# GpSimd takes the inverse square roots of a projection stage and a first attention quarter, whose side work is put in another order

## The chip, the cores and the metric

One Trainium2 chip, all 8 of its cores, one program on each. A core has five engines with a queue each: TensorE (PE, with its weight loads as PEld), VectorE (DVE), ScalarE (ACT), GpSimd (POOL) and SyncE (SP). The cores don't exchange data. Each has one batch of the two and 2048 of its 8192 rows as its own. The metric is the device time of the slowest core in microseconds.

## The reference

One encoder layer. Mixer: a modulated LayerNorm, one projection to q (8 heads), k and v (2 heads each) and a GLU pair of 512 channels; attention over all 8192 rows, beside a convolution branch; both normalised per 64 columns, concatenated, projected, added and normalised. Then a gated MLP with a convolution of width 3. Cut to what the change touches:

```python
u = adaln_modulate(x, shift1, scale1)            # LayerNorm, then *(1 + scale) + shift
q, k, v, glu = jnp.split(u @ w_in[l], split_cols, axis=-1)
q = apply_axial_rope(rms_norm(q.reshape(b, s, N_HEADS, HEAD_DIM), q_norm_g[l]), rope)
k = apply_axial_rope(rms_norm(k.reshape(b, s, N_KV_HEADS, HEAD_DIM), k_norm_g[l]), rope)
attn = rms_norm(gqa_attention(q, k, v), attn_out_g[l])
h = depthwise_conv(a * jax.nn.sigmoid(g), conv_dw_w[l], conv_dw_b[l])    # width 31
h = jax.nn.silu(layer_norm(h, conv_ln_g[l], conv_ln_b[l])) @ w_conv_pw2[l]
h = rms_norm(h.reshape(b, s, CONV_GROUPS, CONV_GROUP_DIM), conv_out_g[l])
```

Every `layer_norm`, `adaln_modulate` and `rms_norm` needs the inverse square root of a variance or mean square plus 1e-6.

## The kernel before

**Projection stage (0 to 368.5 us).** 17 positions p: 16 blocks of 512 rows and, as position 14 (`HALO`), 32 edge rows. All need k and v; the own blocks 1, 5, 9 and 13 (`OWNPOS`) also q and GLU, whose units are handed out over the positions that follow (`QS`, `GS`). At position p each engine works on several blocks:

- SP loads x for p+2 (`load_x`, L760, waits until block p is normalised) and then the rope tables for p+1 (`load_rope`, L770). SP's queue is in order. For an own block, `load_rope` first waits until the last q unit of the previous own block has gone through POOL's product with the sine table (L780), and the next x load is queued behind it.
- DVE takes `stats(p+2)` (L1508, L1513), the gain products and sums of squares of the rope units (L1557, L1583), `uT_evac(p+1)` (L1527), `offset(p+2)` (L1525), the cosine products (L1576), the scaled outputs (L1593) and the GLU (L1622).
- ACT evacuates the transposed rows of p+1 (`st_evac`, L2099: banks 0 to 2 of 4, two columns of 128 x 512 each; `uT_evac` on DVE has the fourth), squares k or q (L2131), copies v (L2117), takes the inverse roots by `rsqrt` (L2077: an activation Ln at L2078, its own wait, an activation Exp at L2080), normalises p+2 (L2097) and does the tanh of the GLU (L2155).
- POOL does two sine products (L927) and an add (L933) per rope unit and issues 16 DMAs (L754) after the rope units of a position that follows one with GLU units (`shuffle`, L736).
- PE transposes, projects k, v, q and GLU (L1066, L1081, L1093, L1107, L1133).

At the end `stage_end` (L634) makes POOL, DVE and SP drain and wait for all others, POOL only after the last of its and SP's shuffle DMAs have landed. Only then POOL loads the late modulation weights (`load_wl`).

**First quarter of attention (368.5 to 755.4 us).** Attention is 1024 items G of 16 query blocks (`qb`) by 64 key tiles. PE's `att(G)` (L1177) makes the scores of G+2 (L1174) and the value products of G (L1187); ACT's exp of both heads of G+2 (L2202, 128 x 1024) is in between; two pairs of score banks and four probability buffers bound how far they run apart. A query block ends in DVE's `att_norm` (L1693 to L1702), and the values of the next block wait for it (L1696). In the first 256 items, side work fills the gaps: five chunks of the convolution branch, the two halo rows of attention, four late modulation vectors, 30 weight folds on POOL (L975 to L981). The table `first_quarter()` (L83) gives each piece an item: "A" convolution matmuls, "st" statistics, "crs" their inverse root, "zn" the LayerNorm products (`conv_zn`, L1744), "th" tanh (L2247), "zT" and "pw" transpose and projection, "r2" the inverse root of the output norm, "cT" the last transposes. Every engine walks the table inside its own loop of items. POOL does not: it does its folds in a row.

**Three later quarters (755.4 to 1813.5 us)** add the output projection and the MLP as fillers, after the values of each item, **and a tail** follows. Their inverse roots stay where they are.

## Time and profile before

| | |
|---|---|
| median of 3 runs | 1994.08 us (1991.93 to 1999.51) |
| the profiled execution | 1993.3 us |
| its span, slowest core (core 1) | 1991.6 us |
| spans of the 8 cores | 1962.8 to 1991.6 us |
| PE, DVE, ACT, POOL busy | 82%, 56%, 73%, 19% |

The span is from the first instruction to the last on the slowest core; 1.7 us lie around it. Busy shares are means over stages with different limits, so each stage is read by itself. "Idle before, releaser" is the time in which an engine stood still just before an instruction and what ended it. The TensorE clock has two levels, 1.2 and 2.4 GHz; the profile gives the granted share of 2.4.

### The profile page before, as it was taken

To read this page: it belongs to the slowest core of one execution; us is meant where nothing else is said; L and a number is where in the kernel's file an instruction comes from. 1 tells how busy PE (TensorE), PEld (TensorE's weight loads), DVE (VectorE), ACT (ScalarE), POOL (GpSimd) and SP (SyncE) were. 2 spreads that over 40 slices of the span, in tenths; PEclk is the share of its full clock that TensorE was granted. 3 is DMA by queue.
4 is the path that set the end of the run, shared out by engine and by line. 5 is a ranking of instruction groups with operands and counts; after the bars stand their busy time and mean duration, and the time that the engine had idled before them with its cause. 6 is when DMAs were issued, how large, how long until landed. Compare 5 with 4: busy or idle time off the path is not lost.

```text
span 1991.6 us, 47350 instructions; the slowest of 8 cores (1962.8 to 1991.6 us)
## 1 busy us (share of the span) xinstructions
PE 1642.3 (82%) x16774; PEld 841.6 (42%) x16774; DVE 1123.9 (56%) x1974; ACT 1453.4 (73%) x1727; POOL 383.7 (19%) x328
## 2 busy tenths in 40 slices
PE   1575775888787778998999998988999898898797
PEld 1554553555444443543334433333433333343343
DVE  2577666245546634356674526666453766645784
ACT  1787776668877797778878876888887788884350
POOL 2255655102633401100000110000011000001141
PEclk9787887689888778789999998999999999999899
DMA  9934421199677421531123442222344212135761
GB/s 214 230 106 154 154 68 64 34 157 140 110 160 165 138 81 46 190 128 60 59 70 102 131 157 73 61 60 59 107 160 134 81 59 60 59 124 169 233 221 43
DMA packets 124821, 230.05 MB, mean 116 GB/s; under 512 B 18160, under 2 KB 64016, under 8 KB 123572
## 3 DMA queue, kind: packets, MB, share of 16 engines
q1 hardware_dynamic: 104292, 180.31, 29.0%
q0 software_dynamic: 20304, 46.71, 12.6%
q8 instruction: 144, 2.36, 0.5%
q14 instruction: 81, 0.66, 0.1%
HBM read 230.64 MB, written 34.09 MB: 133 GB/s over the span
## 4 chain that ended last, share of the span: by engine, by line
PE 58%; DVE 15%; ACT 8%; issue 7%; DMA 5%; POOL 3%; SPq 2%; DVEq 1%; POOLq 0%; ACTq 0%
PE ps L1187 14%; PE ps L1416 13%; PE ps L1174 13%; PE ps L1432 5%; ACT arena L2202 4%; DMA arena<-x_rot 3%; PE ps L1374 2%; PE ps L1448 2%; DMA arena<-w_ada_p 2%; PE ps L1233 1%; PE ps L1133 1%; DVE arena L1978 1%; ACT arena L2097 1%; DVE arena L1974 1%; POOL arena L754 1%
## 5 line engine op out<-in xcount | busy, mean ns | idle before, releaser
L2202 ACT ACTIVATE arena<-ps 128x1024 bf16<-128x1024 f32 x1024 | 1029.6, 1027 | 244.2 <-PE ps L1174 205.4
L1174 PE MATMUL ps<-arena 64*128 64x512 bf16 x2048 | 429.4, 414 | 66.2 <-ACT arena L2202 63.6
L1187 PE MATMUL ps<-arena 128*128 128x65 bf16 x8192 | 457.0, 201 | 25.5 <-DVE arena L1696 22.9
L1187 PEld LDWEIGHTS ps<-arena 128*128 128x128 bf16 x8192 | 328.1, 101 | 287.0 <-issue 286.7
L1416 PE MATMUL ps<-arena 128*128 128x512 bf16 x1408 | 376.8, 387 | 35.9 <-DVE arena L1980 19.2
L1174 PEld LDWEIGHTS ps<-arena 64*128 64x128 bf16 x2048 | 103.3, 94 | 390.8 <-issue 373.2
L997 POOL DMA_DIRECT2D x_s<-arena x17 | 9.8, 578 | 954.8 <-DVE arena L1906 954.8
L1416 PEld LDWEIGHTS ps<-arena 128*128 128x128 bf16 x1408 | 113.9, 99 | 123.7 <-issue 50.4
L1432 PE MATMUL ps<-arena 128*128 128x512 bf16 x528 | 148.4, 388 | 15.9 <-DVE arena L1882 9.8
L1978 DVE SCALAR_TENSOR_TENSOR arena<-ps,arena 128x511 f32<-128x511 f32 x176 | 131.7, 748 | 20.5 <-ACT arena L2336 5.2
L1980 DVE SCALAR_TENSOR_TENSOR arena<-ps,arena 128x510 f32<-128x510 f32 x176 | 131.7, 748 | 19.7 <-DVE arena L1978 1.8
L2078 ACT ACTIVATE arena<-arena 128x8 f32<-128x8 f32 (+5 forms) x127 | 37.4, 295 | 109.6 <-DVE arena L1513 38.8
L1973 DVE COPY arena<-ps 128x2 f32<-128x2 f32 x132 | 20.9, 159 | 156.6 <-PE ps L1416 151.2
L1974 DVE TENSOR_SCALAR arena<-ps,arena 128x512 f32<-128x512 f32 x132 | 105.8, 802 | 0.0
L1508 DVE BATCH_NORM_STATS2 arena<-arena 128x6 f32<-128x512 f32 x130 | 79.3, 677 | 46.3 <-DMA arena<-x_rot 46.2
L927 POOL TENSOR_TENSOR arena<-arena 128x256 f32<-128x256 f32 (+1 forms) x66 | 61.0, 944 | 177.4 <-DVE arena L1557 174.8
L1374 PE MATMUL ps<-arena 128*128 128x512 bf16 (+1 forms) x272 | 82.1, 400 | 14.8 <-DVE arena L1980 5.5
L2019 DVE SCALAR_TENSOR_TENSOR arena<-arena,ps 128x512 f32<-128x512 f32 x32 | 22.0, 686 | 123.0 <-PE ps L1432 108.5
L1066 PE MATMUL ps<-arena 128*128 128x128 bf16 (+1 forms) x520 | 48.4, 267 | 48.7 <-ACT arena L2097 34.5
L2097 ACT ACTIVATE arena<-arena 128x1024 bf16<-128x1024 f32 (+1 forms) x65 | 75.4, 1230 | 1.2 <-DVE arena L1525 0.7
L981 POOL TENSOR_TENSOR arena<-arena 128x1024 bf16<-128x1024 f32 x22 | 54.6, 2492 | 90.0 <-DMA wdn_s<-arena 72.4
L2107 ACT ACTIVATE arena<-ps,arena 128x512 bf16<-128x512 bf16 (+1 forms) x102 | 67.8, 769 | 5.5 <-PE ps L1066 5.5
(149 smaller groups left out, 1939.9 us busy)
## 6 DMA issues: line engine op xcount, KB each, us to landing
arena<-wup_s SPq DMA_DIRECT2D x220, 256.0 KB, 2.7
arena<-wdn_s SPq DMA_DIRECT2D x154, 256.0 KB, 3.5
arena<-x_rot SPq DMA_DIRECT2D x32, 1024.0 KB, 11.5
wup_s<-w_up_p POOLq DMA_DIRECT2D x4, 2816.0 KB, 29.4
arena<-w_dn_p SPq DMA_DIRECT2D x22, 512.0 KB, 4.3
arena<-w_ada_p POOLq DMA_DIRECT2D x8, 1024.0 KB, 11.2
arena<-x_rot SPq DMA_DIRECT2D x16, 512.0 KB
x_s<-arena POOLq DMA_DIRECT2D x16, 512.0 KB, 4.6
```

The costliest lines, as they stand in the source:

```text
L1174: mm = e.matmul(ps[:, 2 * (G % 2) + kv, :], lhsT=kT[hp, kt * 128:(kt + 1) * 128], rhs=qT[hp, qb, :], start=True, stop=True)
L1187: mm = e.matmul(ps[:, 4 + kv, j * 65:(j + 1) * 65], lhsT=P[G % NP][:, kv, j * 128:(j + 1) * 128], rhs=Vx[:, kt, kv, :], start=(kt == 0 and ...
L1374: mm = e.matmul(ps[:n, bank(u), :], lhsT=lt, rhs=wo[:, k, hf * 512:(hf + 1) * 512], start=(first and k == ks[0]), stop=(final and k == ks[1]))
L1416: mm = e.matmul(ps[:, bank(u), :], lhsT=ring[i % NRING][:, kc * 128:(kc + 1) * 128], rhs=u2T[:, kc, :], start=(kc == 0), stop=(kc == 7))
L1432: mm = e.matmul(ps[:, bank(u), :], lhsT=GT[:, cc, t * 128:(t + 1) * 128], rhs=ring[r % NRING][:, (cc % 2) * 512:(cc % 2) * 512 + 512], sta ...
L1508: mine(e.bn_stats(out=st6[:n, t, hf, :], in_=xs[p % 2][:n, t, hf * 512:(hf + 1) * 512]))
L1974: mine(e.tensor_scalar(out=a, in0=pp, scalar1=w2, scalar2=vcol(V_FB + ch), op0=ALU.mult, op1=ALU.add))
L1978: mine(e.scalar_tensor_tensor(out=a[:, 1:512], in0=pp[:, 0:511], scalar=w1, in1=a[:, 1:512], op0=ALU.mult, op1=ALU.add))
L1980: e.scalar_tensor_tensor(out=a[:, 2:512], in0=pp[:, 0:510], scalar=w0, in1=a[:, 2:512], op0=ALU.mult, op1=ALU.add).then_inc(S(bank_sem(u)), 1)
L2097: e.activation(out=xn[b][:n, t, :], in_=xs[b][:n, t, :], func=AF.Identity, scale=rstd[b][:n, t:t + 1], bias=nmr[b][:n, t:t + 1]).then_inc( ...
L2107: ev = e.activation(out=uT(p)[:, kc, :n], in_=psb(TBANK[kp])[:, kk * 512:kk * 512 + n], func=AF.Identity, scale=mcol(M_SC1P + kc), bias=mc ...
L2202: e.activation(out=P[G % NP], in_=ps[:, 2 * (G % 2):2 * (G % 2) + 2, :], func=AF.Exp, scale=0.125).then_inc(S("exp_rdy"), 1)
```

## The change

Inverse square roots of the projection stage, the convolution branch, the halo rows and the first three query blocks go to POOL: `root` is a tensor_scalar (times scale, plus 1e-6), a wait for itself, and a tensor_tensor with the operation pow, whose second operand is a broadcast column of -0.5. In the projection stage these are 17 + 33 roots of 128 x 4 and 128 x 8 (or 32 rows), later 14 more. `uT_evac` is gone from DVE: ACT evacuates all four banks, the fourth ahead of its squares. `stage_end` is split: POOL no longer waits for the shuffles (SP and PE do), issues the first two modulation loads before its drain, and DVE waits for PE, ACT and POOL alone. `conv_zn` is done per row group, two items apart. POOL now walks the table too, with a fold every 6 items. At the first item of a query block PE does its fillers before the values.

```diff
+    put(22, "norm")
+    put(26, "rs")
+    for h in range(8):
+        put(25 + 6 * h, "M", h)
+        b = 26 + 42 * c if c < 4 else 200
...
-            zT, gap, r2, cT = b + 42, 5, b + 64, b + 70
+            stats, rs, zn, th, zT, gap, r2, cT = b + 32, b + 35, b + 36, b + 38, b + 45, 5, b + 68, b + 72
...
-        put(zn, "zn", c)
         for t in range(conv_nt(c)):
-            put(th + t, "th", c, t)
-            put(th + t + 1, "z", c, t)
+            put(zn + 2 * t, "zn", c, t)
+            put(th + 2 * t, "th", c, t)
+            put(th + 2 * t + 2, "z", c, t)
...
+    for qb in range(3):
+        put(64 * qb + 67, "ars", qb)
+    for i in range(30):
+        put(74 + 6 * i, "fold", i)
...
-        def stage_end(e, me, k):
-            e.drain().then_inc(S("stage_" + me), 1)
+        def stage_wait(e, others):
+            for other in others:
+                e.wait_ge(S("stage_" + other), 1)
...
         def prog_pool(e):
+            def root(ap_in, ap_out, expo, scale):
+                e.tensor_scalar(out=ap_out, in0=ap_in, scalar1=scale, scalar2=EPS, op0=ALU.mult, op1=ALU.add).then_inc(S("pool_self"), 1)
+                own_n[0] += 1
+                e.wait_ge(S("pool_self"), own_n[0])
+                return e.tensor_tensor(out=ap_out, in0=ap_out, in1=expo, op=ALU.pow)
...
                 tt.then_inc(S("rp_t2"), 1)
+                rope_rs(r)
                 e.wait_ge(S("rp_t2"), r + 1)
                 e.wait_ge(S("rp_t1"), r + 1)
                 e.tensor_tensor(out=r_t1[b][:n], in0=r_t1[b][:n], in1=r_t2[:n], op=ALU.add).then_inc(S("rp_add"), 1)
+            st_rstd(0)
+            st_rstd(1)
             for p in range(NPOS):
+                if p + 2 < NPOS:
+                    st_rstd(p + 2)
...
-            for b in range(2):
-                e.wait_ge(S(f"h_mv{b}"), HMV[NGP][b])
-            for v in G_SP:
-                e.wait_ge(S(f"h_sp{v}"), 256)
-            e.wait_ge(S("hx_mv"), 16 * 32)
-            stage_end(e, "pool", 1)
+            e.wait_ge(S("xn_a"), NRM[NPOS - 1])
             load_wl(0)
             load_wl(1)
+            e.drain().then_inc(S("stage_pool"), 1)
+            stage_wait(e, ("pe", "dve", "act"))
...
             for s in range(256):
-                att(s)
-                next(first)
+                ahead(s)
+                if s > 0 and s % NKT == 0:
+                    next(first)
+                    values(s)
+                else:
+                    values(s)
+                    next(first)
...
             for s in range(768):
-                att(256 + s)
+                ahead(256 + s)
+                if s % NKT:
+                    values(256 + s)
                 while done < PLAN[s]:
                     filler(done)
                     done += 1
+                if s % NKT == 0:
+                    values(256 + s)
...
-            st_evac(0, (0, 1, 2))
+            st_evac(0, (0, 1, 2, 3))
             for p in range(NPOS):
                 if p + 1 < NPOS:
-                    st_evac(p + 1, (0, 1, 2))
+                    st_evac(p + 1, (0, 1, 2, 3))
```

POOL's queue in the projection stage before, from the sine products of a q unit at position 11 to those of the q unit at position 12, for which SP waits (L927 sine product, L933 add, L754 shuffle):

```order
L927 TENSOR_TENSOR arena<-arena 128x16x16 x2
L933 TENSOR_TENSOR arena<-arena 128x512
L754 DMA arena<-arena 32x2x128 x16
L927 TENSOR_TENSOR arena<-arena 128x16x16 x2
L933 TENSOR_TENSOR arena<-arena 128x512
L927 TENSOR_TENSOR arena<-arena 128x16x16 x2
```

The same place now (L972 sine product, L979 add, L752 shuffle; L903 and L906 are the two halves of a root):

```order
L972 TENSOR_TENSOR arena<-arena 128x16x16 x2
L903 TENSOR_SCALAR arena<-arena 128x8
L906 TENSOR_TENSOR arena<-arena 128x8
L979 TENSOR_TENSOR arena<-arena 128x512
L752 DMA arena<-arena 32x2x128 x16
L903 TENSOR_SCALAR arena<-arena 32x1
L906 TENSOR_TENSOR arena<-arena 32x1
L972 TENSOR_TENSOR arena<-arena 128x16x16 x2
L903 TENSOR_SCALAR arena<-arena 128x8
L906 TENSOR_TENSOR arena<-arena 128x8
L979 TENSOR_TENSOR arena<-arena 128x512
L972 TENSOR_TENSOR arena<-arena 128x16x16 x2
```

Three roots stand between: of the q unit, of the statistics of block 14 (32 x 1), and of the k unit.

ACT's queue in the projection stage before, over one position with GLU units (L2097 normalises, L2078 and L2080 are a root, L2155 tanh, L2143 and L2145 evacuate k and q, L2107 evacuates the transposed rows, L2131 squares, L2117 copies v):

```order
L2097 ACTIVATE arena<-arena 128x1024 x4
L2078 ACTIVATE arena<-arena 128x8
L2080 ACTIVATE arena<-arena 128x8
L2155 ACTIVATE arena<-ps 128x512 x2
L2145 ACTIVATE arena<-ps 128x512
L2107 ACTIVATE arena<-ps,arena 128x512 x6
L2131 ACTIVATE arena<-ps 128x512
L2117 ACTIVATE arena<-ps 128x8x64
L2078 ACTIVATE arena<-arena 128x4
L2080 ACTIVATE arena<-arena 128x4
L2143 ACTIVATE arena<-ps 128x512
L2131 ACTIVATE arena<-ps 128x512
```

The same stretch now (L2154 normalises, L2207 tanh, L2195 and L2197 evacuate k and q, L2164 transposed rows, L2188 squares, L2174 v):

```order
L2154 ACTIVATE arena<-arena 128x1024 x4
L2207 ACTIVATE arena<-ps 128x512 x2
L2197 ACTIVATE arena<-ps 128x512
L2164 ACTIVATE arena<-ps,arena 128x512 x8
L2188 ACTIVATE arena<-ps 128x512
L2174 ACTIVATE arena<-ps 128x8x64
L2195 ACTIVATE arena<-ps 128x512
L2188 ACTIVATE arena<-ps 128x512
```

The roots are gone, and eight instead of six evacuations stand ahead of the square.

PE's queue before, where the second quarter begins (L1174 scores, L1187 values, L1352 the first filler):

```order
L1174 MATMUL ps<-arena 128x512 x2
L1187 MATMUL ps<-arena 128x65 x8
L1352 MATMUL ps<-arena 128x128 x4
L1174 MATMUL ps<-arena 128x512 x2
L1187 MATMUL ps<-arena 128x65 x8
```

And now (L1240 scores, L1255 values, L1424 the filler):

```order
L1240 MATMUL ps<-arena 128x512 x2
L1424 MATMUL ps<-arena 128x128 x4
L1255 MATMUL ps<-arena 128x65 x8
L1240 MATMUL ps<-arena 128x512 x2
L1255 MATMUL ps<-arena 128x65 x8
```

The filler has moved ahead of the first values of the query block.

## Rows read from the trace of the kernel before

**Rows 1.** Engines' busy us (x instructions), PE clock, DMA share, GB/s, by stretch

```profile
0.00:368.50 368.50, 219.45 (x2256) 165.90 (x2256) 226.59 (x443) 238.45 (x386) 169.19 (x206) 0.83 0.51 134
368.50:755.40 386.90, 311.90 (x3910) 189.26 (x3908) 183.07 (x228) 308.46 (x357) 107.60 (x51) 0.81 0.62 127
755.40:1813.50 1058.10, 964.18 (x9938) 421.10 (x9936) 589.06 (x1097) 853.42 (x912) 69.76 (x38) 0.95 0.30 96
```

**Rows 2.** Who waited for whom on SP's queue: total us, times, longest

```profile
SPq L780 <- DVE arena L1576: 53.5, 3, 18.0
```

**Rows 3.** POOL in order of time, 262 to 288 us: start, us, instruction [idle before]

```profile
264.69 1.42 POOL L927 TENSOR_TENSOR arena<-arena 128x256 f32<-128x256 f32 x2 [10.56 <-DVE arena L1557]
268.16 1.59 POOL L933 TENSOR_TENSOR arena<-arena 128x512 f32<-128x512 f32 x1 [2.05 <-DVE arena L1576]
...
273.54 8.53 POOL L754 DMA_DIRECT2D arena<-arena  x16
282.09 2.03 POOL L927 TENSOR_TENSOR arena<-arena 128x256 f32<-128x256 f32 x2
...
285.79 2.07 POOL L927 TENSOR_TENSOR arena<-arena 128x256 f32<-128x256 f32 x2 [0.20 <-POOL arena L933]
```

**Rows 4.** DVE in order of time: the statistics that follow the blocked x load

```profile
299.74 2.47 DVE L1508 BATCH_NORM_STATS2 arena<-arena 128x6 f32<-128x512 f32 x4 [1.47 <-DMA arena<-x_rot]
```

**Rows 5.** ACT in order of time, 229 to 318 us, four rows

```profile
229.25 1.28 ACT L2078 ACT_TABLE_LOAD   x1 [4.68 <-DVE arena L1513]
...
232.81 4.63 ACT L2097 ACTIVATE arena<-arena 128x1024 bf16<-128x1024 f32 x4 [0.21 <-issue]
...
253.73 1.28 ACT L2155 ACT_TABLE_LOAD   x1
...
317.70 4.63 ACT L2097 ACTIVATE arena<-arena 128x1024 bf16<-128x1024 f32 x4
```

**Rows 6.** POOL's last shuffle, in order of time

```profile
311.71 8.54 POOL L754 DMA_DIRECT2D arena<-arena  x16
```

**Rows 7.** ACT's groups, projection stage: busy us, mean ns | idle before <-releaser

```profile
L2107 ACT ACTIVATE arena<-ps,arena 128x512 bf16<-128x512 bf16 (+1 forms) x102 | 67.8, 769 | 5.5 <-PE ps L1066 5.5
L2155 ACT ACT_TABLE_LOAD x9 | 11.5, 1283 | 1.2 <-PE ps L1133 0.7 <-issue 0.4
L2078 ACT ACT_TABLE_LOAD x8 | 10.3, 1283 | 17.6 <-DVE arena L1513 17.5
```

**Rows 8.** POOL's smallest instruction on the page of groups

```profile
L434 POOL MEMSET const-float32-0.0<- 128x1 f32 x1 | 0.1, 98 | 0.5 <-issue 0.5
```

**Rows 9.** ACT's groups, first quarter

```profile
L2078 ACT ACT_TABLE_LOAD x7 | 9.0, 1283 | 0.1
L2247 ACT ACT_TABLE_LOAD x6 | 7.7, 1283 | 10.6 <-DVE arena L1751 10.6
L2078 ACT ACTIVATE arena<-arena 128x4 f32<-128x4 f32 (+5 forms) x14 | 4.4, 314 | 1.3 <-DVE arena L1777 1.3
L2080 ACT ACTIVATE arena<-arena 128x4 f32<-128x4 f32 (+5 forms) x14 | 3.0, 213 | 1.3
```

**Rows 10.** PE in order of time, first quarter: scores that waited for ACT

```profile
433.63 0.39 PE L1174 MATMUL ps<-arena 64*128 64x512 bf16 x2 [1.62 <-ACT arena L2202]
...
668.78 0.61 PE L1174 MATMUL ps<-arena 64*128 64x512 bf16 x2 [4.44 <-ACT arena L2202]
...
748.89 0.39 PE L1174 MATMUL ps<-arena 64*128 64x512 bf16 x2 [2.13 <-ACT arena L2202]
```

**Rows 11.** PE, the first late modulation matmuls, in order of time

```profile
413.32 3.46 PE L1309 MATMUL ps<-arena 128*128 128x512 bf16 x8 [5.25 <-DMA arena<-w_ada_p]
```

**Rows 12.** Waits of the later quarters: total us, times, longest; a filler's matmul

```profile
PE ps L1187 <- DVE arena L1696: 19.4, 12, 3.0
...
L1416 PE MATMUL ps<-arena 128*128 128x512 bf16 x1408 | 376.8, 387 | 35.9 <-DVE arena L1980 19.2
```

**Rows 13.** POOL's first fold on the wdn weights: it waited for its load

```profile
550.92 5.11 POOL L981 TENSOR_TENSOR arena<-arena 128x1024 bf16<-128x1024 f32 x2 [17.57 <-DMA arena<-w_dn_p]
```

More of the change, by code:

```diff
@@ L1175, in qk, with ahead, values @@
                 mm.then_inc(S("pe_qk"), 1)
-            def att(G):
-                qb, kt = divmod(G, NKT)
+            def ahead(G):
                 if G + 2 < NITEM:
                     qk(G + 2)
+            def values(G):
+                qb, kt = divmod(G, NKT)
                 if kt == 0:
@@ L1639, in prog_dve @@
             e.wait_ge(S("mod1_rdy"), 1)
-            uT_evac(0)
             no = [0]
@@ L2448 @@
     vcommon[:, V_EPS] = EPS
+    vcommon[:, V_NH] = -0.5
     ws = np.zeros((4, 32, 16, 9, 4), f32)
```

179 lines of the change are left out of this document (87 added, 92 removed).

## The prediction

> **What bounds the kernel now.** I read the busy time by stretch first [rows 1]. In the later quarters PE is busy 964 of 1058 us at a granted clock of 0.95: PE bounds them. In the first quarter PE has 312 and ACT 308 of 387 us, at clock 0.81: neither is full, so what costs there is each time that one of them stands still and the other follows. In the projection stage nobody is full. There the waits of SP's queue tell why [rows 2]: three times, 53.5 us in all, the rope load of an own block waits, and the x load stands behind it. The order of time shows what it waits for [rows 3]. At position 12 of the projection POOL issues its 16 shuffle DMAs for 8.5 us, from 273.54 to 282.09, only then does the sine product of k, the add and the sine product of q, which ends at 287.86. The x load that follows is awaited by DVE until 299.74 [rows 4]. So POOL's own instructions between 262 and 288 us are in the chain, in a stretch in which the busy table gives POOL 169 of 368 us [rows 1]. That is the first thing to see: the engine that takes the new work is light on average and the last one at the place.
>
> **What happens per root.** A root on POOL is two instructions with its own semaphore between; that gap is 0.2 us in [rows 3]. The trace before has no pow and nothing of 8 columns on POOL. From below: two instructions like the memset of one column, 0.1 us each [rows 8], make R = 0.4 us. From above: two like the add of 128 x 512, 1.59 us each [rows 3], make R = 3.4 us. The tensor_scalar is a plain operation and small, so I give it the memset's 0.1; pow is not plain, and I give it the 0.71 us of one sine product of 128 x 256 (1.42 for two [rows 3]). R = 1.0 us.
>
> By the Trainium skill (GPSIMD Engine Reference, Performance versus the Vector engine) a two-input elementwise instruction on this engine takes about 2.6 cycles per element with a fixed dispatch. The sine product agrees (0.71 us for 256 columns); carried over to pow on 8 columns the rule would put R near the lower end, 0.4, and that is the first rival below.
>
> **Projection stage.** ACT loses its roots with 17 table loads of 1.28 us [rows 7] and gains 34 evacuations of 0.77 us [rows 7]. They are not a sum for the path; I follow one round of four positions. Gains upstream: at position 9 the normalisation starts at 232.81 behind a table load at 229.25 and a root [rows 5]; with R = 1.0 on an idle POOL it can start about 231.2, 1.6 us earlier. At position 10 the tanh stands behind a table load at 253.73 [rows 5]: 1.3 us. Together -2.9. The two extra evacuations stand ahead of the squares, which makes the gain product of k some 1 us later; at position 10 POOL is inside its shuffle then, and that hides it. Without that cover it would be 1 us per round.
>
> Costs, in POOL's queue of [rows 3]: the root of the statistics starts when DVE has them, 1.3 us ahead of 264.69 where POOL was idle; the root of the k unit falls into the 2.05 us that the add at 268.16 waited for DVE's cosine product, which itself no longer stands behind ACT's root. At R = 1.0 that add ends 1.0 us earlier than before. Three more roots (q unit, block 14, k unit of position 12) lie wholly in the chain: 3 x (1.0 + 0.2) = +3.6. So a round costs +3.6 - 1.0 - 2.9 = -0.3, and there are three: -1. The last shuffle ends at 320.25 (311.71 + 8.54 [rows 6]), after the statistics of block 16 were ready; ACT took that root itself and normalised at 317.70 [rows 5]. Now the root comes at 321.3 and the normalisation about 321.6; the tanh that stands behind it is late by +2.2. At the halo's GLU, where ACT is awaited, one table load goes: -1.3 [rows 7]. Sum at R = 1.0: -0.1, so 0. At R = 0.4 the three roots cost 1.8 and the add gains 1.6: -2.7 a round, -8 in all. At R = 3.4 the three cost 10.8 and the add ends 3.7 late: +11.6 a round, +38 in all. DVE's uT_evac, 1 us per position, is hidden: DVE waits there.
>
> **First quarter.** Removed from ACT: 13 table loads, 16.7 us; 28 small activations, 7.4 us; and 10.6 us in which ACT waited at the tanh for DVE's LayerNorm products [rows 9], since these are now spread two items apart. What that gives is not 34.7 us but what PE waited: right behind these instructions PE's scores waited for ACT 16 times of over 0.6 us, 30.7 us in all, the first at 433.63, the longest 4.44 us at 668.78, the last at 748.89 [rows 10]. The rest was covered by the items that run ahead. The tanh activations themselves stay, so I take 80% of it: -25. The first late modulation matmuls waited 5.25 us for w_ada [rows 11]; that load is now issued at the end of the projection stage and not behind the shuffles: -5. With fewer stops the granted clock should rise from 0.81 towards the 0.95 of the quarters without such stops [rows 1]; fully it would take 312 x (1 - 0.81/0.95) = 46 us off PE's busy time, but not off the path; I take a tenth: -5. Sum -35, bounds -18 (half of the waits, nothing of the clock, w_ada 3) and -51 (all of the waits, w_ada, a third of the clock's 46).
>
> By the Trainium skill (ScalarE: Activation LUTs, What ACT_TABLE_LOAD costs) every switch of sets is 1.28 us of load plus about 1.38 us of drain. The load agrees with [rows 9]; the drain does not show: the loads at 253.73 and in the group of seven start with at most 0.1 us of idle before them [rows 5, 9]. By the page the 13 loads would be worth 34.6 us instead of 16.7, by the rows 16.7.
>
> **Added waits there.** POOL's roots of the convolution stand between folds. A root at "crs" has three items, some 4 us, until "zn"; behind it in DVE's queue stand all evacuations, and behind those PE's banks. It is on time if the fold ahead of it is. The fold that read w_dn first waited 17.6 us for its load [rows 13]; with a fold every six items (9 us) SP has the next buffer loaded before. If that cover is gone, see below.
>
> **Later quarters.** PE waited 12 times, 19.4 us, for DVE to free the values' banks [rows 12]. Fillers now come first. By the plan 7 of the 12 starts of a query block have one (5 have none); one filler is two matmuls, by the row of 0.387 us each, which overlap, about 0.45 us, and one start has three: 6 x 0.45 + 1.3 = -4. Bounds 0 and -8.
>
> **Sum.** 0 - 35 - 4 = -39. The profiled execution took 1993.3 us (span 1991.6 and 1.7 around it), 0.8 below the median shown: 1993.3 - 39 = 1954.3, I say 1954.
>
> **Rivals.**
> - *Roots near the lower bound.* R = 0.4 (projection -8), nearly all of PE's waits and twice the clock's share (-45): 1993.3 - 8 - 45 - 4 = 1936. For it: eight columns are few. Against: pow is nowhere in this trace. Chance 0.22.
> - *Dear roots.* R = 2.7: the three cost 8.7 and the add is 2.4 late, +8.2 a round, +27 in all with positions 14 to 16: 1981. Chance 0.13.
> - *Slower: pow lengthens POOL's chain past everything gained.* Place: POOL between two x loads, [rows 3]. From R = 3.4 the stage costs the 39 us that the rest gains; at R = 5 the three roots cost 15.6 and the add is 6.9 late, +59 for three rounds, +63 with the end: 2017. For it: the chain is there and five roots a round stand in it. Against: nothing on POOL of this width takes over 1.6 us. Chance 0.11.
> - *The roots wait behind folds.* The first quarter's gain goes again: DVE waits at "zn" for POOL, which waits for a weight load, eight times some 4 us: -35 + 32: 1990. For it: waits like 17.6 us [rows 13]. Against: the pace of six items. Chance 0.08.
> - The forecast, 1942 to 1968: 0.46.
>
> **How the numbers follow.** The range leaves out the slower rival and the edge of the fold rival, 0.1 each side at most: from 1924 (R = 0.4, first quarter -51, later -8, which is 1926) to 1988. The forecast's own range is 1942 to 1968. What a measurement of this kernel can tell from no change is about 0.5%, 10 us. Faster by more: 0.46 + 0.22 + 0.12 (most of dear roots) = 0.80. Within: 0.01 + 0.08 + 0.01 = 0.10. Slower: 0.10.
>
> **What would show it.** Right: a root of 1.0 us on POOL from the start of its first half to the start of what follows; the x loads of blocks 7, 11 and 15 within 2 us of 140, 214 and 288; no table load before 755 us but the first; the first quarter in about 352 us at a clock above 0.84; PE's waits on ACT behind tanh under 6 us; no 5 us wait at the first modulation matmuls. Wrong: roots over 2 us, which show as rounds of over 80 us between blocked x loads; DVE idle at the LayerNorm products with POOL as releaser; or a first quarter in which PE's waits have moved to DVE's evacuations.

## The result: slower by 1.5%; the projection stage grew by more than the kernel did

The changed kernel is slower: the ratio of its time to that of the kernel before, run by run on the same chip, is 1.0147 with a 95% interval of 1.0096 to 1.0199. The medians of four runs each are 2048.7 and 1995.8 us; the profiled execution of the changed kernel took 2028.4 us (span 2026.4, core 4). In some executions of any kernel here the cores of a die run at a lower granted clock and take some per cent longer; all ratios leave these out, two of the changed kernel's four runs among them, so its ratio rests on 2028.4 and 2017.0 us, and 2048.7 is too high a median to set beside 1995.8. The forecast was 1954 us.

A stage is not equally long on all cores, so from here on a stage is the mean of the eight cores of one profiled execution. It ends on each core with the first score matmul, with DVE's reciprocal of query block 3, and with that of block 15.

| mean of 8 cores, us | before | changed | forecast |
|---|---|---|---|
| projection stage | 362.3 | 397.9 | +0 |
| first quarter | 381.1 | 376.3 | -35 |
| three later quarters | 1063.0 | 1060.3 | -4 |
| from there to the end | 171.8 | 171.2 | 0 |
| PE's waits in the first quarter | 67.4 | 70.7 | |
| granted clock, first quarter | 0.828 | 0.834 | |

PE's waits are those that something ended; idle time that the profile puts down to nothing is left out.

The three stretches of the slowest core, which answer to [rows 1] (PE, PEld, DVE, ACT and POOL busy, then the clock):

```profile
0.00:403.20 403.20, 225.36 (x2238) 161.63 (x2256) 218.89 (x409) 216.67 (x303) 252.28 (x308) 0.82 0.48 122
403.20:791.50 388.30, 306.97 (x3892) 186.43 (x3912) 195.01 (x229) 285.97 (x316) 145.11 (x78) 0.81 0.60 120
791.50:1854.10 1062.60, 955.04 (x9791) 422.39 (x9958) 594.31 (x1102) 854.82 (x914) 70.97 (x40) 0.95 0.31 98
```

ACT has indeed lost 22 us in each of the first two stages, and POOL has gained 83 in the first and 38 in the second. The time did not follow ACT. What a root costs is in POOL's groups, shapes kept apart (L903 is the first half of a root, L906 the pow; count, busy us and mean ns, idle before):

```profile
L906 POOL TENSOR_TENSOR arena<-arena 128x8 f32<-128x8 f32 x35 | 58.2, 1663 | 5.5 <-POOL arena L903 0.4
L906 POOL TENSOR_TENSOR arena<-arena 128x32 f32<-128x32 f32 x4 | 22.2, 5555 | 0.6
L906 POOL TENSOR_TENSOR arena<-arena 128x4 f32<-128x4 f32 x20 | 20.4, 1021 | 3.0 <-POOL arena L903 0.2
L903 POOL TENSOR_SCALAR arena<-arena 128x4 f32<-128x4 f32 x20 | 3.9, 197 | 124.5 <-DVE arena L1589 103.8 <-DVE arena L1800 20.3
L906 POOL TENSOR_TENSOR arena<-arena 1x16 f32<-1x16 f32 x1 | 2.9, 2883 | 0.1
```

From 4 to 8 to 32 columns pow takes 1.02, 1.66 and 5.56 us: some 0.38 us and 0.16 us for each column. The row of one partition lies on the same line (0.38 + 16 x 0.16 = 2.9), so it is columns that cost and not elements. With its first half and what lies between, a root is 2.0 us at 8 columns (the median of 35; the mean is 2.2, as some first halves are slower) and 1.4 at 4, where the forecast took 1.0 for all.

**Where the round grows.** POOL in order of time from its shuffle at position 10 on (start, us, instruction), beside [rows 3]:

```profile
258.65 8.58 POOL L752 DMA_DIRECT2D arena<-arena  x16
267.30 0.19 POOL L903 TENSOR_SCALAR arena<-arena 128x4 f32<-128x4 f32 x1
267.64 1.03 POOL L906 TENSOR_TENSOR arena<-arena 128x4 f32<-128x4 f32 x1
268.65 1.93 POOL L972 TENSOR_TENSOR arena<-arena 128x256 f32<-128x256 f32 x2
270.67 0.52 POOL L903 TENSOR_SCALAR arena<-arena 128x8 f32<-128x8 f32 x1
271.34 1.63 POOL L906 TENSOR_TENSOR arena<-arena 128x8 f32<-128x8 f32 x1
272.94 1.26 POOL L979 TENSOR_TENSOR arena<-arena 128x512 f32<-128x512 f32 x1
```

DVE and ACT at the same place (L1589 ends the statistics, L1601 is `offset`, L2154 normalises):

```profile
259.73 0.42 DVE L1589 BATCH_NORM_AGGREGATE arena<-arena 128x2 f32<-128x12 f32 x4 [0.17 <-DVE arena L1584]
...
268.84 0.55 DVE L1601 SCALAR_TENSOR_TENSOR arena<-arena 128x4 f32<-128x4 f32 x1 [6.29 <-POOL arena L906]
...
269.54 4.63 ACT L2154 ACTIVATE arena<-arena 128x1024 bf16<-128x1024 f32 x4 [6.13 <-DVE arena L1601]
```

The statistics are ready at 260.15. Their root stands in POOL's queue behind the 16 shuffle DMAs and comes out at 268.67. DVE stands still for 6.29 us with the products of the rope units queued behind, and ACT waits with it. Before, ACT did this root itself. Between 100 and 355 us on core 4 DVE waits this way six times, 37.5 us in all. SP's queue waits longer for the last own q unit, too, 68.1 us for the 53.5 of [rows 2]:

```profile
SPq L778 <- DVE arena L1641: 68.1, 3, 22.8
```

**Where the first quarter's gain went.** Who PE waited for between 403.2 and 791.5 us (total us, times, longest; L1240 scores, the others side work):

```profile
PE ps L1240 <- ACT arena L2247: 24.3, 56, 5.4
PE ps L1333 <- DVE arena L1846: 17.1, 4, 6.0
PE ps L1312 <- DVE arena L1828: 10.1, 3, 7.3
PE ps L1301 <- DVE arena L1789: 8.0, 5, 3.2
PE ps L1377 <- DVE arena L1859: 7.0, 1, 7.0
```

Before, on its slowest core, the scores waited 46.5 us for ACT, and the same four kinds of side work together some 11 us, 5.2 of them for w_ada [rows 11]; now they wait 42 for DVE alone. The waits of the scores for ACT, some of which [rows 10] show, fell by 22 us as meant. At least as much came back behind DVE. The means of the eight cores say the same: PE's waits for ACT fell from 53.5 to 33.0 us, those for DVE rose from 10.1 to 37.2. One place shows a part of it: the root of a chunk's output norm is 32 columns wide. POOL, DVE and PE there:

```profile
544.40 0.22 POOL L903 TENSOR_SCALAR arena<-arena 128x32 f32<-128x32 f32 x1
544.77 5.45 POOL L906 TENSOR_TENSOR arena<-arena 128x32 f32<-128x32 f32 x1
...
550.33 5.41 DVE L1846 TENSOR_TENSOR arena<-arena 128x512 bf16<-128x512 f32 x4 [10.87 <-POOL arena L906]
...
553.34 0.58 PE L1333 MATMUL ps<-arena 128*128 128x128 bf16 x4 [6.01 <-DVE arena L1846]
```

DVE's scaled output stands one item behind the root; it waits 10.87 us (for some 5 us POOL is still in its folds, then come 5.8 us of root), and PE's transposes of that output wait 6.01 us.

### The profile page after: what moved, and what is told of

Its sections match the earlier page's. It is cut to its first block, busy times and chain, and to the rows that moved or that the text cites. A ratio compares the mean times of both kernels' runs of the same rounds, so it can differ in the third digit from the quotient of the medians.

```text
span 2026.4 us, 47112 instructions; the slowest of 8 cores (1994.7 to 2026.4 us)
## 1 busy us (share of the span) xinstructions
PE 1631.7 (81%) x16556; PEld 834.8 (41%) x16774; DVE 1128.3 (56%) x1940; ACT 1409.4 (70%) x1604; POOL 504.4 (25%) x456
## 4 chain that ended last, share of the span: by engine, by line
PE 49%; DVE 17%; DMA 10%; issue 9%; POOL 8%; ACT 4%; POOLq 1%; DVEq 1%; SPq 0%; ACTq 0%
PE ps L1488 13%; PE ps L1255 12%; PE ps L1240 11%; PE ps L1504 4%; DMA wdn_s<-arena 3%; DMA arena<-x_rot 3%; POOL arena L752 2%; ACT arena L2247 2%; PE ps L1446 2%; PE ps L1520 2%; DMA arena<-w_ada_p 2%; POOL arena L906 2%; DVE arena L2040 1%; POOLq L1007 1%; DVE arena L2036 1%
## 5 line engine op out<-in xcount | busy, mean ns | idle before, releaser
L1255 PE MATMUL ps<-arena 128*128 128x65 bf16 x8192 | 457.1, 201 | 18.9 <-DVE arena L1759 15.7
L1240 PE MATMUL ps<-arena 64*128 64x512 bf16 x2048 | 430.9, 416 | 47.8 <-ACT arena L2247 43.1
L1255 PEld LDWEIGHTS ps<-arena 128*128 128x128 bf16 x8192 | 328.4, 101 | 281.7 <-issue 281.5
L1488 PE MATMUL ps<-arena 128*128 128x512 bf16 x1304 | 358.6, 387 | 42.5 <-DVE arena L2042 19.2
L1240 PEld LDWEIGHTS ps<-arena 64*128 64x128 bf16 x2048 | 103.0, 94 | 370.4 <-issue 352.1
L1504 PE MATMUL ps<-arena 128*128 128x512 bf16 x484 | 140.1, 389 | 17.6 <-DVE arena L1944 9.5
L2154 ACT ACTIVATE arena<-arena 128x1024 bf16<-128x1024 f32 (+1 forms) x65 | 75.4, 1229 | 105.7 <-DVE arena L1601 105.7
L906 POOL TENSOR_TENSOR arena<-arena 128x8 f32<-128x8 f32 (+3 forms) x64 | 107.3, 1677 | 9.8 <-POOL arena L903 0.6
L1199 PE MATMUL ps<-arena 128*128 128x512 bf16 (+1 forms) x320 | 72.9, 389 | 39.1 <-DVE arena L1622 35.5
L2164 ACT ACTIVATE arena<-ps,arena 128x512 bf16<-128x512 bf16 (+1 forms) x136 | 90.6, 765 | 16.0 <-PE ps L1132 16.0
L1446 PE MATMUL ps<-arena 128*128 128x512 bf16 (+1 forms) x242 | 75.4, 398 | 18.6 <-DVE arena L2042 6.0
```

What stands on the lines that cost most here:

```text
L906: return e.tensor_tensor(out=ap_out, in0=ap_out, in1=expo, op=ALU.pow)
L1240: mm = e.matmul(ps[:, 2 * (G % 2) + kv, :], lhsT=kT[hp, kt * 128:(kt + 1) * 128], rhs=qT[hp, qb, :], start=True, stop=True)
L1255: mm = e.matmul(ps[:, 4 + kv, j * 65:(j + 1) * 65], lhsT=P[G % NP][:, kv, j * 128:(j + 1) * 128], rhs=Vx[:, kt, kv, :], start=(kt == 0 and ...
L1446: mm = e.matmul(ps[:n, bank(u), :], lhsT=lt, rhs=wo[:, k, hf * 512:(hf + 1) * 512], start=(first and k == ks[0]), stop=(final and k == ks[1]))
L1488: mm = e.matmul(ps[:, bank(u), :], lhsT=ring[i % NRING][:, kc * 128:(kc + 1) * 128], rhs=u2T[:, kc, :], start=(kc == 0), stop=(kc == 7))
L1504: mm = e.matmul(ps[:, bank(u), :], lhsT=GT[:, cc, t * 128:(t + 1) * 128], rhs=ring[r % NRING][:, (cc % 2) * 512:(cc % 2) * 512 + 512], sta ...
```

## Experiments

Stages are means over the eight cores of one profiled execution, ratios are to the kernel before on the same chip. All start from the changed kernel except where a base is named.

| kernel | projection | first quarter | later | ratio (95%) |
|---|---|---|---|---|
| multiplication for every pow | 366.4 | 354.8 | 1062.6 | 0.991 (0.989 to 0.994) |
| ... in the projection stage alone | 368.6 | 377.0 | 1060.4 | 0.999 (0.996 to 1.001) |
| ... in the first quarter alone | 398.9 | 360.6 | 1061.0 | 1.006 (1.003 to 1.009) |
| statistics' roots on ACT | 376.3 | 376.4 | 1062.6 | 1.006 (1.003 to 1.009) |
| rope roots on ACT | 373.6 | 376.5 | 1061.0 | 1.004 (1.002 to 1.007) |
| statistics' root ahead of the shuffle | 388.3 | 375.5 | 1060.7 | 1.010 (1.008 to 1.011) |
| fourth bank on DVE | 390.3 | 374.0 | 1063.6 | 1.012 (1.011 to 1.014) |
| statistics' roots on ACT and fourth bank on DVE | 370.6 | 374.1 | 1061.4 | 1.006 (1.002 to 1.010) |
| projection stage as before | 364.8 | 383.4 | 1062.4 | 0.997 (0.992 to 1.002) |
| that, and the first quarter's roots on ACT | 364.9 | 379.8 | 1060.3 | 0.997 (0.994 to 0.999) |
| output three items later | 398.1 | 379.1 | 1059.4 | none |
| both: projection as before, output later | | | | 0.999 (0.996 to 1.002) |
| projection as before, wide root split by row groups | 360.0 | 366.2 | 1059.7 | 0.993 (0.990 to 0.995) |
| that again | 362.7 | 364.9 | 1061.0 | 0.994 (0.991 to 0.996) |
| that, with POOL's drain first | 363.4 | 372.5 | 1060.6 | 0.994 (0.992 to 0.997) |

The projection stage as before took 360.0 to 364.9 us in the five kernels that have it so, the changed one 397.9 to 398.9 in three. So a difference of some 5 us between two rows is at the edge of what one profile can tell.

### What pow costs by its duration

```diff
-                return e.tensor_tensor(out=ap_out, in0=ap_out, in1=expo, op=ALU.pow)
+                return e.tensor_tensor(out=ap_out, in0=ap_out, in1=expo, op=ALU.mult)
```

> The changed kernel with pow replaced by a multiplication in every root on POOL (the second half of a root; so all normalisations get wrong factors and the output is not the reference's). Queue places, waits and instruction counts stay. Stages are read as means over the eight cores: before, the projection stage ends at 362 us, the first quarter takes 381 and the later ones 1063; changed, 398, 376 and 1060. Theory A (place): the projection stage is long because the root of the statistics stands in POOL's queue behind the 16 shuffle DMAs (8.6 us), so DVE's offset and ACT's normalisation wait 6 us once in each pair of positions. Then a cheap second half saves only some 1.5 us for each root in the chain, the wait for the shuffle stays, and the stage ends at 380 to 392. Theory B (duration): the 1.65 us of pow on 8 columns in POOL's chain are the cause; then the stage ends at 362 to 368. First quarter: if the 5.6 us of pow on 32 columns hold DVE's and with it PE's evacuations up, it falls to 350 to 362; if it is POOL's folds ahead of the roots in the queue, it stays at 370 to 378.

This kernel leaves the inverse root out, so it serves for its time alone. The same instructions stand in the same queue places, with a second half of 0.23 us at 8 columns:

```profile
L906 POOL TENSOR_TENSOR arena<-arena 128x8 f32<-128x8 f32 x35 | 8.2, 234 | 5.5 <-POOL arena L903 0.4
L906 POOL TENSOR_TENSOR arena<-arena 128x32 f32<-128x32 f32 x4 | 1.5, 364 | 0.6
```

The projection stage ends at 366.4, the first quarter takes 354.8, and the kernel is 0.9% faster than the one before. That is theory B for the stage, and the duration for the quarter too. Theory A, place alone, falls: 31.5 of 35.6 us go with the duration. DVE's wait at the offset, 100 to 355 us on core 4, shows what place does without duration:

```profile
DVE arena L1601 <- POOL arena L906: 17.7, 6, 6.4
```

The changed kernel had 37.5 us there. So 17.7 us of waiting behind the shuffle stayed, and the stage was 4 us longer than before: such a wait need not be on the path. But here the scores work on other numbers, which could change the clock, so the edit was then made in one stage at a time.

> The changed kernel with pow replaced by a multiplication in the 14 roots of the first quarter alone (convolution, halo rows, query blocks; these normalisations get wrong factors). The projection stage and with it q, k and v are as in the changed kernel, so the scores of the first quarter work on the same numbers. If the duration of pow is what holds the first quarter (theory D), it takes 352 to 360 us as in the run with all of pow replaced (355), and the projection stage stays at 396 to 400. If that run was short because its scores were made of other numbers, or because its projection stage was short (theory G), the first quarter stays at 370 to 378.

> The changed kernel with pow replaced by a multiplication in the 50 roots of the projection stage alone (LayerNorm and rope units get wrong factors, so q and k are other numbers); in the first quarter pow stays. Theory B (duration): the projection stage ends at 364 to 368, and by theory D the first quarter stays at 372 to 380. By theory G (other numbers in the scores, or a short projection stage, are what shortens the quarter) the first quarter falls to 352 to 362.

The first gives 398.9 and 360.6: with the same q, k and v the quarter is 15.7 us shorter, a little outside the 352 to 360 that was expected. The second gives 368.6, just above its 364 to 368 and 29.3 less than the changed kernel, and leaves the quarter at 377.0. So each stage answers to its own pow, and theory G falls. In the second kernel the projection stage, too, works on other numbers, and its granted clock is 0.87 for the changed kernel's 0.84 (mean of 8 cores). But the kernel with the rope roots on ACT, which is below and whose numbers are the right ones, has 0.87 there as well, so that clock needs no other numbers. The two single edits give 45 us together, the one in both stages 53; the 8 us between them stay open, and part of them lies within the scatter of single profiles.

### Which roots of the projection stage

> The changed kernel with the roots of the LayerNorm statistics (17, 4 columns) of the projection stage back on ACT as Ln and Exp, where they stood before; the 33 roots of the rope units stay on POOL with pow. Theory A (place, the root of the statistics behind the shuffle): most of the 36 us go, the stage ends at 364 to 376 although 33 pow of 1.65 us stay. Theory B (duration of pow): the rope roots are the larger part, and the stage ends at 388 to 396. First quarter and later ones as in the changed kernel (376 and 1060 within 4).

376.3: between A's 364 to 376 and B's 388 to 396, at A's edge.

> The changed kernel with the 33 roots of the rope units back on ACT; the 17 roots of the statistics stay on POOL (1.4 us each, one of two behind the shuffle DMAs), and ACT evacuates four banks. If the place of the statistics' roots behind the shuffle is a cost by itself, the stage stays at 380 to 388 (changed 398, before 362; with the statistics' roots on ACT and the rope roots on POOL it was 376). If the rope roots in POOL's chain are what makes the shuffle and the root behind it late, it ends at 368 to 376.

373.6: the second case. Without the rope roots, the statistics' roots cost much less than expected from the place, and DVE waits less for them (L1600 is `offset` here; core 4, 100 to 355 us, the changed kernel's row was 37.5 us):

```profile
DVE arena L1600 <- POOL arena L906: 12.8, 6, 6.9
```

> The changed kernel with the roots of the statistics on ACT and the fourth bank on DVE, so that only the 33 rope roots with pow on POOL are left of the change in the projection stage. With the fourth bank on ACT the stage ended at 376. If the evacuations cost by themselves, it ends at 368 to 372; if they cost only where ACT's lateness meets POOL's root of the statistics, at 374 to 378. What is above 362 is then the price of the rope roots: 33 of 2.0 us, 66 us of POOL's time.

370.6, the first case. So the rope roots alone cost about 8 us, and the evacuations about 6 beside them (376.3 less 370.6).

The period between every second shuffle of POOL tells what one round of four positions costs (second to fourth, mean of 8 cores): before 72.9 us, rope roots alone 76.3, statistics' roots and evacuations 74.3, all together 83.6, all with a cheap pow 73.2. So the parts are not additive: 3.4 and 1.4 apart, 10.7 together. The fourth bank is not what makes the difference: with both kinds of root on POOL and that bank on DVE (the kernel under "The fourth bank") the round is 83.3 us. What I read from this is that the rope roots alone delay only what stands behind them, and the statistics' roots are alone short enough to fit; together each makes the other late, since POOL's chain runs into the shuffle and the shuffle into the next statistics. No run takes this apart further.

### Is it the place behind the shuffle?

```diff
                     st_rstd(p + 2)
+                if 2 <= p <= SPSH + 1:
+                    for k in GS[p - 2]:
+                        shuffle(e, *k)
                 for r in range(NRU):
                     if RPOS[r] == p:
                         rope_pool(r)
-                if 1 <= p <= SPSH:
-                    for k in GS[p - 1]:
-                        shuffle(e, *k)
```

> The changed kernel with one move in POOL's queue: the shuffle DMAs of a position are issued after the next root of the statistics and not ahead of it. No instruction is added or removed. Theory A (place): DVE's offset no longer waits 6 us for POOL in every pair of positions; the stage ends at 370 to 380. It keeps the pow on the path, so it is some us above the run with these roots on ACT. Theory B (duration): the stage stays at 393 to 400. Against A: POOL may now wait for DVE's statistics with the shuffle behind it, which gives some of it back.

388.3, between the two ranges. DVE's waits in the same window, 100 to 355 us on core 4 (L1601 `offset`, L1658 the scaled output of a rope unit, behind POOL's add L979), first of the changed kernel:

```profile
DVE arena L1601 <- POOL arena L906: 37.5, 6, 8.7
DVE arena L1658 <- POOL arena L979: 18.5, 12, 1.8
```

and of this one:

```profile
DVE arena L1658 <- POOL arena L979: 54.1, 12, 9.9
DVE arena L1601 <- POOL arena L906: 1.7, 1, 1.7
```

The wait at the offset is gone and stands at the add, 55.8 us in both together for 56.0 in the changed kernel. The round stays at 83.7 us (83.6). The order chooses who waits, POOL's queue is full either way; the 9.6 us that did go lie outside these rounds, and no run says where they come from.

### The fourth bank

> The changed kernel with the fourth bank of transposed rows evacuated by DVE again (in its former place), all roots as in the changed kernel. Theory A (place of the root of the statistics): the stage stays within 5 us of 398, since ACT stands 6 us ahead of the normalisation in any case. Theory C (the two extra evacuations of 0.77 us ahead of ACT's squares delay the gain products of k and with them POOL's chain by some 1 us in each of 16 positions): the stage ends at 380 to 388.

390.3, between theory A's 393 to 403 and theory C's 380 to 388, so 7.6 us for the fourth bank. The times of POOL's shuffles tell where they are (mean of 8 cores): the first starts 2.6 us earlier than in the changed kernel (125.1 for 127.7), the last 4.9 earlier (333.4 for 338.3), and the stage ends 7.6 earlier. So the rounds between hold 2.3 of it, under 1 us a round, and the two ends the rest. The forecast had all of it at nothing, hidden by POOL's shuffle.

### The first quarter by itself

> The changed kernel with the projection stage as it was before (all 50 roots on ACT, the fourth bank on DVE); the split end of the stage, the new table with its roots on POOL and the order of fillers stay. Stages as means over the cores. If the two halves of the change don't touch each other, the projection stage ends at 360 to 364 us (before 362), the first quarter takes 374 to 378 (changed 376, before 381) and the later ones 1060: 8 us faster than before in all, ratio 0.996. Rival: the first quarter gained nothing because the projection stage left PE's clock or the loads in another state; then it comes out below 370.

364.8, 383.4, 1062.4, and a ratio of 0.997 whose interval takes in no change. That is as expected in the ratio, but the quarter is 5 us above its range. The same quarter after a longer projection stage took 374 to 377 in seven kernels. The cores of this one profile tell them apart: cores 0 to 3 took 370 to 378 us, 374.8 in the mean and as expected, cores 4 to 7 took 385 to 398 at a granted clock of 0.81 for 0.83. This execution (2004.7 us) is also the longest of the nine behind the ratio, whose median is 1991.7. So 383.4 is too high for this quarter.

> As the run before this one, with the roots of the first quarter back on ACT too (Ln and Exp, 13 table loads), at the places that the new table gives them. So what is left of the change is the spread table, the folds between items, the split stage end and fillers ahead of values. Theory D (pow on 32 columns, 5.6 us, holds DVE's evacuations): the roots take 2 us each and the first quarter takes 362 to 372, less than with pow although ACT has 24 us more to do. Theory E (ACT's time is what counts, and POOL's roots gain it): it takes 380 to 392.

379.8: outside both ranges, above theory D's 362 to 372 and just under theory E's 380 to 392. With the roots on ACT, PE waits 67.4 us in the quarter, as much as in the kernel before (67.4) and near the run with pow on POOL (69.6). Only who is waited for differs: ACT for 46.9 us of them and DVE for 17.7 here, ACT 28.3 and DVE 39.4 there. So Ln and Exp with their table loads cost the quarter about as much as pow does, and the spread table by itself gains nothing that shows in the quarter.

### More distance behind the wide root

```diff
-            put(cT + 3 * t, "cT", c, t)
-            put(cT + 3 * t + 1, "cTx", c, t)
+            put(cT + (3 if c < 4 else 0) + 3 * t, "cT", c, t)
+            put(cT + (3 if c < 4 else 0) + 3 * t + 1, "cTx", c, t)
...
-        put(r2 + 1, "out", c)
+        put(r2 + (4 if c < 4 else 1), "out", c)
```

> The changed kernel with one difference in its table: the scaled output of a convolution chunk (which needs the root of 128 x 32) stands four items behind that root and not one, and the last transposes three items later. pow stays where it is. Theory D (distance too short for a 5.9 us root): the wait of DVE for it, 30.3 us in the changed kernel, falls under 8, and the first quarter takes 356 to 366. Theory F (POOL's queue is what is late, with folds that wait for their stores up to 24 us): the wait stays over 20 us and the quarter at 372 to 378. The projection stage ends at 396 to 400 in either case.

> Both repairs: the projection stage as before (roots on ACT, fourth bank on DVE) and the output four items behind its root. By theory D: projection stage 362, first quarter 356 to 366, later ones 1060: 1991 - 15 to - 28, so 1963 to 1976 us, ratio 0.986 to 0.992. By theory F it equals the run with the projection stage as before.

379.1 in the first kernel, for which there is no ratio, just above theory F's 372 to 378. The second, for which there are no stages to compare, has 0.999, where theory D had 0.986 to 0.992 and its base has 0.997. DVE's waits for this root hardly fell (on the slowest cores 27.6 us for 30.3). The same place in the first of the two:

```profile
546.59 5.40 DVE L1846 TENSOR_TENSOR arena<-arena 128x512 bf16<-128x512 f32 x4 [9.59 <-POOL arena L906]
```

The numbers say theory F, but the run with pow as a multiplication in the quarter alone says D: the folds are untouched there, and DVE's wait for this root is 3.5 us for 25.6 in the changed kernel (mean of 8 cores). What failed is the repair: DVE has little work between the two places of the table, so it comes to the wait nearly as early as before. Items order an engine's queue; they make nobody wait.

### The wide root split

Base: projection stage as before. Each row group gets its own root, and DVE has the next group's evacuation and sums between a root and its use.

```diff
+            put(zT + gap * t + 5, "r2", c, t)
...
-        put(r2, "r2", c)
...
                         conv_ms(c, t)
-                    for (c,) in pieces("out", s):
-                        conv_out(c)
+                        if t >= 1:
+                            conv_out(c, t - 1)
+                    for (c,) in pieces("out", s):
+                        conv_out(c, conv_nt(c) - 1)
```

> The kernel with the projection stage as before (first quarter there 383 us, changed 376), with the root of 128 x 32 split: each row group of 8 columns gets its own root right after its sums of squares, and its scaled output follows after the next row group's sums, so that DVE has other work in between. Theory D: the waits of DVE for this root, 30 us in the changed kernel, fall under 10 and the first quarter takes 358 to 370, the kernel 1966 to 1980 us, ratio 0.984 to 0.992. Theory F (POOL's folds ahead of the roots in its queue, which wait for their stores): DVE's waits stay over 15 us and the first quarter over 374.

The kernel is 0.7% faster than the one before (1975.3 us median, ratio 0.9926, a little above the 0.984 to 0.992 expected) and the first quarter takes 366.2. DVE's waits at the output in the first quarter, first of the base (L1855) and then of this one (L1853), slowest cores:

```profile
DVE arena L1855 <- POOL arena L906: 28.4, 5, 10.4
```

```profile
DVE arena L1853 <- POOL arena L906: 9.9, 5, 4.2
```

In the mean of the eight cores they fell from 26.8 to 6.5 us.

> The kernel with the root split by row groups once more, beside the run before this one on the same chip. It should again be at a ratio of 0.990 to 0.995 to the kernel before.

Again: 0.9938, 362.7 and 364.9. This version beats both kernels.

### The end of the projection stage

The forecast took 5 us off for w_ada. In the changed kernel the first late modulation matmuls waited no longer for the load but for a bank, 6.96 us; DVE first and PE last:

```profile
425.52 0.69 DVE L1740 COPY arena<-arena 128x1024 bf16<-128x1024 bf16 x1 [22.00 <-POOLq L1007]
430.16 19.56 DVE L1744 TENSOR_TENSOR arena<-arena 128x4608 bf16<-128x4608 f32 x4 [3.95 <-DMA arena<-ws]
...
451.47 0.27 DVE L1859 TENSOR_SCALAR arena<-ps,arena 8x64 f32<-8x64 f32 x1
...
452.27 3.03 PE L1377 MATMUL ps<-arena 128*128 128x512 bf16 x7 [6.96 <-DVE arena L1859]
```

DVE waits 22.0 us for POOL's stage signal (L1007; 23.4 before, where POOL first waited until the shuffles had landed and drained ahead of these loads), then 19.6 us of products stand ahead of the bank.

```diff
+            e.drain().then_inc(S("stage_pool"), 1)
             load_wl(0)
             load_wl(1)
-            e.drain().then_inc(S("stage_pool"), 1)
```

> The kernel with the root split by row groups, with one move: POOL's drain, for whose signal DVE waits 18 to 22 us at the start of attention, stands ahead of the two loads of late modulation weights (1 MB each) and not behind them. Theory H (the drain waits for these loads to land): DVE's wait falls to under 4 us, DVE's products with the convolution weights start some 18 us earlier, and the 7 us in which PE waits for the evacuation of the halo rows behind them go; the first quarter falls by 5 to 8 us from 366. Theory I (the drain takes that long by itself, or waits for the shuffles): the wait stays at 18 to 22 us and the time within 3 us.

Its DVE at the same place, behind what SP issued before (slowest core):

```profile
372.38 12.05 SPq L752 DMA_DIRECT2D arena<-arena  x16
384.70 0.63 SPq L800 DMA_DIRECT2D arena<-ws  x1
...
373.88 0.69 DVE L1748 COPY arena<-arena 128x1024 bf16<-128x1024 bf16 x1 [4.70 <-PEq L1379]
395.35 19.56 DVE L1752 TENSOR_TENSOR arena<-arena 128x4608 bf16<-128x4608 f32 x4 [20.77 <-DMA arena<-ws]
```

The signal came early, as theory H says (the 4.70 us are for PE, and no core waits for POOL any more), so with these loads ahead the drain was what held it. The rest of theory H missed. The products did not start earlier (on core 7 at 392.5 us, for 391.0 in its partner, the kernel without this move): they wait 20.77 us for `ws`, whose load (L800) stands in SP's queue behind SP's own last shuffles (L752). One more wait had stood behind the first. The first quarter did not fall by 5 to 8 us either; in the mean it is 372.5 for its partner's 364.9. All of that is on cores 6 and 7, which took 394 and 397 us; the other six have 364.9 for 365.1. The ratio, 0.9944, is that of its partner (0.9938).

## Why the prediction was wrong, step by step

Two sums failed. The projection stage was forecast at +0 and grew by 35.6 us; the first quarter was forecast at -35 and lost 4.8. The later quarters and the end made it 3 shorter. The steps:

**Which engine and which place.** Right: POOL's instructions between two x loads are the chain of the projection stage, and five roots a round in it made rounds of over 80 us, which the prediction named as the sign of being wrong. Its slower rival came, with its mechanism and place; but that rival needed R = 3.4 to cancel the 39 us that the rest would gain. The time turned at R = 2.0, because the stage cost more per root than the sum says and the rest gained 8. That its 2017 us lies near the measured 2017 and 2028 is luck: it took R = 5.

**"Pow is not plain, and I give it the 0.71 us of one sine product"**: missed, 1.66 us at 8 columns. The bounds (0.4 to 3.4 for R) held the 2.0. By the prediction's own sum R = 2.0 would have given 3 x 2.2 for the three roots, some 0.9 for the add (it has -1.0 at R = 1.0, +2.4 at 2.7 and +3.7 at 3.4) and -2.9 upstream, +4.6 a round, and with the end about +16 for the stage. The stage grew by 35.6. So the size of R explains less than half of the miss, and the sum itself was short by some 20.

**"The root of the statistics starts when DVE has them, 1.3 us ahead of where POOL was idle"**: true at positions without a shuffle. In every other position it stands behind 8.6 us of DMA issues, as the row at 267.30 shows, and the order printed ahead of the prediction had it there. The prediction counted it as one of three roots in the chain, by its own duration, and not as what DVE and ACT would wait for. The wait by itself was not the cost, as the run with the multiplication shows; what the prediction lacked is that the two kinds of root together delay more than their sum (rounds of +3.4 and +1.4 apart, +10.7 together). The stage answered to pow with 29.3 us for the 1.4 us that a multiplication saves at 8 columns (0.8 at 4), where the prediction's sum, from R = 2.0 to the 0.6 of a root by multiplication, has some 21.

**"About 1 us later, hidden by the shuffle"** (the two extra evacuations): missed. 7.6 us with all roots on POOL, about 6 with the statistics' roots on ACT. Most of the 7.6 lies ahead of the first shuffle and behind the last, where there is no such cover and where the prediction did not look; in the rounds it is under 1 us each.

**Upstream gains of 2.9 us a round**: they did not show. With pow a multiplication the round was 73.2 us for 72.9, where the sum has -1.9 at R = 0.6. That kernel still has the fourth bank on ACT, and no run takes the two apart.

**First quarter, "80% of PE's waits: -25", with nothing for the "added waits there"**: PE's waits for ACT fell by 20.5 us, so that part came. The step that failed is the added waits, put at nothing: those for DVE rose by 27.1, to DVE's evacuations, the third sign of being wrong that the prediction named, and the sum of all went from 67.4 to 70.7 us. A part of it is the wide root: the prediction priced 14 roots under the heading of the folds and looked at "crs" alone, whose three items were enough (DVE waited 5.1 us there in three times). It did not look at "r2", 32 columns and one item ahead of its use. With pow a multiplication in this quarter PE waited 24.6 us for DVE and not 37.2, and the quarter was 360.6, a gain of 20.5 for the forecast's 35. So 12.6 of the 27.1 us answer to the duration of pow; what brought the other 14.5 no run isolates.

**w_ada -5**: PE's waits for loads in the quarter fell from 3.6 to 0.5 us (mean of 8 cores), and one of 5.7 us (6.96 on core 4) for a bank behind DVE's products took their place. **Clock -5**: 0.828 before, 0.834 after; with PE's waits down to 57 us it was 0.849. It rose where the waits went, and here they did not.

**Roots behind folds** (a rival): seen, as at 544.40, but worth little by itself, since with every pow a multiplication the folds stayed and DVE's waits for that root fell from 30.3 to 4.4 us on the slowest cores.

**Later quarters -4**: about right, -2.7 in the means and 19.4 to 15.1 us in PE's waits of [rows 12]:

```profile
PE ps L1255 <- DVE arena L1759: 15.1, 10, 3.0
```

Fifteen profiles with the new order lie between 1059.4 and 1063.6 for the one of 1063.0 before, so this is near what can be told, and no run has the order of fillers alone.

**The cheap rival.** The multiplication on POOL grew from 0.23 to 0.36 us between 8 and 32 columns, 5 ns a column; pow grew by 3.89 us, 162 ns a column. By the Trainium skill (GPSIMD Engine Reference, Performance versus the Vector engine) a two-input elementwise instruction takes about 2.6 cycles per element; the prediction carried that over to 8 columns of pow, as an estimate near R = 0.4. The trace agrees for a product (0.71 us for the 256 columns of a sine product in [rows 3]), but pow costs some thirty times as much per column as a multiplication in its place, and the measurement decides.

## What to carry to other kernels

Before work is moved to a lightly loaded engine, follow its queue at the place, and price the new instruction from a measurement at each width that it has; an operation of another kind has no neighbour in the trace. A short result that other engines wait for is at risk behind a block of DMA issues or a wide instruction in an in-order queue: here it cost little while the queue had slack (4 us with cheap roots in the same places) and much once the queue was full. Split a wide slow operation by pieces and put the waiting engine's own work between a piece and its use; a later place in a table alone buys nothing if nothing stands in between.

## What was not expected of the hardware

- pow on GpSimd: about 0.38 us and 0.16 us for each column, the same for 1, 32 and 128 partitions (1x16 2.88 us, 32x8 1.64, 128x8 1.66, 128x32 5.56). A multiplication in its place takes 0.23 and 0.36 us at 8 and 32 columns.
- With POOL's drain behind two loads of 1 MB, DVE waited 14 to 25 us for its signal on every core of every such profile; with the drain ahead of them that wait was gone on all eight.
- Roots as pow on POOL and as Ln and Exp with table loads on ACT cost this first quarter about the same (374 to 377 and 380 us), though ACT has some 25 us less to do with the first.
